# Two heads in one stationary operand: the level loop of a triangular inverse, with X^T in a split order of columns

## The chip, the cores and the metric

The kernel runs on the 8 cores of one Trainium2 chip, two dies of four cores (cores 0 to 3 and 4 to 7). All cores run the same program; each works out the last 128 of the 1,024 tokens in its own window of the sequence. The metric is the device time of one execution in microseconds (us), that of the slowest core. Profiles are of the slowest core of one execution, here core 4. The engines are TensorE (PE; its weight loads are PEld), VectorE (DVE), ScalarE (ACT), GpSimd (POOL) and the DMA queue of SyncE (SP).

## What is computed

One layer: an input projection, a gated delta rule over chunks with four heads (branch A), sliding-window attention (branch B), a merge, and a large sparse feed-forward part. The change lies in one step of branch A, the inverse of a unit lower triangular matrix for each head and chunk:

```python
kb = kc * bt[..., None]
lower = jnp.where(strict, jnp.einsum('nbhid,nbhjd->nbhij', kb, kc) * gam, 0.0)
eye = jnp.eye(CHUNK, dtype=f32)
t_inv = lax.linalg.triangular_solve(eye + lower, jnp.broadcast_to(eye, lower.shape),
                                    left_side=True, lower=True, unit_diagonal=True)
u = jnp.einsum('nbhij,nbhje->nbhie', t_inv, vc * bt[..., None])
w = jnp.einsum('nbhij,nbhjd->nbhid', t_inv, kb * jnp.exp(g)[..., None])
```

The kernel uses tiles of 128 tokens. X, the inverse of I + L, is built by doubling: at level 0 the blocks are 2 by 2, and level s joins two finished blocks of 2^s columns: X becomes X - X low_s X, where low_s is L masked to the lower left blocks of that level. There are 7 levels (0 to 6), 8 tiles and 4 heads.

## The kernel before

The program is written by hand: each engine has its own list of instructions, and semaphores tie them together. Nothing is reordered by a planner; the order of the code is the order in each engine's queue.

The eight tiles are taken in three batches, tiles 0 to 2, 3 to 5, and 6 and 7. A batch begins with the Gram products of the keys (TensorE), which VectorE masks and scales into L. GpSimd masks L into low_s, one 128x512 operation for each tile and level, all four heads at once; the masks of one batch alternate between the buffers lowa and lowb. At level 0 TensorE transposes low_0, and VectorE makes X and X^T from it (lines 1521 and 1522).

Each of the levels 1 to 6 is a chain for each tile:

- TensorE transposes X^T to X (four transposes, line 801; not in level 1) and multiplies low_s X^T (four products, line 651 within the helper `mul`); semaphore lv_s.
- ScalarE copies X and the product, named t, out of PSUM (lines 1173 and 1174); semaphore lv_t1.
- TensorE multiplies X with t for each head; semaphore lv_p.
- VectorE subtracts the product from the right columns of each pair of blocks of X^T, in place, 128x256 (line 1527); semaphore lv_x, for which the next level's transposes wait.

After each level every engine has a list `between` with other work: on VectorE late slabs of the modulation matrix (`late_ada`, line 1303, 32 slabs of 512 KB through three buffers, 13 in the first batch and 19 in the second, each buffer loaded again once VectorE has read it), steps of the scan over tiles, and the softmax of the attention; on TensorE the scan's products, transposes of values and two rows of the modulation (`mod_row`); on GpSimd, between levels, the products kbe and kd and the two `mod_diag` (line 499). Behind the last level of a batch TensorE makes the final products from X^T, which ScalarE copies to u and wT, and the Gram products of the next batch wait for that copy.

Behind the third batch come the last steps of the scan and the output projection of the branches. Its weights w_up are issued by SyncE as soon as value transposes of the last tile are done, and the weights wo only after `av_mm`, the product that reads the last u, since wo overwrites the buffers of the batches. The feed-forward part with its 212 split units follows on wo.

## Time and profile before

| | |
|---|---|
| median of 3 runs | 983.84 us (978.28 to 986.21) |
| the profiled execution | 983.07 us, span of its slowest core 981.2 us |
| spans of the 8 cores | 947.6 to 981.2 us |
| first batch of the level loop | 215 to 282 us |
| second batch | 282 to 350 us |
| third batch | 350 to 409 us |

The profile is read here by stages, not over the whole span: PE is busy for 88% of the span, but the change touches only the 194 us between 215 and 409 us. A timeline row gives the start of a group of equal instructions, how long from the first start to the last end, the instruction, and in brackets the idle time of its engine before it with what ended that. An instruction that overlaps its neighbour shows a duration longer than its step to the next.

### The profile page before, as it was taken

What the parts mean: (1) busy time and instruction counts of PE and PEld (TensorE: products, weight loads), DVE (VectorE), ACT (ScalarE), POOL (GpSimd) and SP (SyncE); (2) the same over time, 40 slices, a digit from 0 to 9 for tenths busy, and PEclk for the clock granted to TensorE, in tenths of its full rate; (3) what the DMA queues carried; (4) which work ended last, traced back from release to release, by engine and by line L of the source; (5) the groups of instructions that cost most, each with busy time, mean ns of one, the idle gap of its engine ahead of it and who ended that gap; (6) DMA issues with size and microseconds to landing.
All of it is one profiled execution on the core that took longest, in us unless ns stands there. A gap on an engine that the chain in (4) does not pass through costs nothing.

```text
span 981.2 us, 11703 instructions; the slowest of 8 cores (947.6 to 981.2 us)
## 1 busy us (share of the span) xinstructions
PE 868.2 (88%) x4401; PEld 654.7 (67%) x4401; DVE 672.5 (69%) x1080; ACT 467.7 (48%) x756; POOL 137.5 (14%) x96
## 2 busy tenths in 40 slices
PE   6099999997999979978989999988999999868986
PEld 2087788556899969835956666666788666545665
DVE  2898693217857853221299957999998877646876
ACT  3143201753544523313244454555777766546765
POOL 0170000029628627000000000000000000000000
PEclk9589999999999989989999999999999999988999
DMA  8940148410453634089589998656699999999993
GB/s 261 324 141 1 43 171 263 167 53 15 114 165 88 172 107 156 17 281 331 206 265 314 318 316 276 202 174 179 206 322 303 322 298 298 249 177 281 318 298 156
DMA packets 62956, 204.82 MB, mean 209 GB/s; under 512 B 5298, under 2 KB 10034, under 8 KB 61748
## 3 DMA queue, kind: packets, MB, share of 16 engines
q1 hardware_dynamic: 62900, 204.08, 67.5%
q8 instruction: 35, 0.57, 0.3%
q14 instruction: 21, 0.17, 0.1%
HBM read 203.53 MB, written 0.52 MB: 208 GB/s over the span
## 4 chain that ended last, share of the span: by engine, by line
PE 47%; DMA 24%; DVE 19%; ACT 4%; POOL 4%; issue 1%; SPq 0%; DVEq 0%; ACTq 0%
DMA raw<-in_v 19%; PE ps L651 9%; PE ps L551 6%; PE ps L552 6%; PE ps L553 6%; PE ps L917 5%; PE ps L657 4%; DVE low_part L1592 3%; DMA ada<-in_adaT 3%; PE ps L863 3%; DVE hot L1683 2%; DMA wo<-in_w_out 2%; PE ps L849 2%; ACT high_part L1229 2%; POOL lowb L522 1%; DVE W L1696 1%
## 5 line engine op out<-in xcount | busy, mean ns | idle before, releaser
L1592 DVE TENSOR_TENSOR low_part<-raw,high_part 128x1024 fp32r<-128x1024 f32 x212 | 256.3, 1221 | 85.8 <-ACT high_part L1229 83.5
L1229 ACT ACTIVATE high_part<-raw 128x1024 fp32r<-128x1024 f32 x212 | 221.7, 1058 | 97.7 <-DMA raw<-in_v 78.2
L551 PE MATMUL ps<-high_part,wthi 128*128 128x512 f32 x256 | 110.3, 431 | 29.2 <-DVE low_part L1592 28.7
L552 PE MATMUL ps<-low_part,wthi 128*128 128x512 f32 x256 | 102.9, 402 | 0.0
L553 PE MATMUL ps<-high_part,wtlo 128*128 128x512 f32 x256 | 102.9, 402 | 0.0
L551 PEld LDWEIGHTS ps<-high_part,wthi 128*128 128x128 f32 x256 | 49.3, 192 | 67.9 <-DVE low_part L1592 35.9
L917 PE MATMUL ps<-raw,h2T 128*128 128x512 f32 x176 | 82.7, 593 | 0.0
L551 PE MATMUL ps<-high_part,h2hi 128*128 128x512 f32 x168 | 74.8, 445 | 4.1 <-DVE low_part L1592 4.1
L551 PE MATMUL ps<-hhi,whi 128*128 128x512 f32 x128 | 51.7, 404 | 26.7 <-DVE hlo L1331 26.7
L553 PE MATMUL ps<-high_part,h2lo 128*128 128x512 f32 x168 | 66.1, 394 | 0.0
L552 PE MATMUL ps<-low_part,h2hi 128*128 128x512 f32 x168 | 65.8, 391 | 0.0
L553 PEld LDWEIGHTS ps<-high_part,wtlo 128*128 128x128 f32 x256 | 49.5, 193 | 11.6
L552 PEld LDWEIGHTS ps<-low_part,wthi 128*128 128x128 f32 x256 | 49.7, 194 | 7.6
L1303 DVE CUSTOM_DVE_ANT_0 XH<-XH,silcb 128x1024 f32<-128x1024 f32 x32 | 50.0, 1596 | 5.1 <-DMA XH<-in_adaT 4.9
L522 POOL TENSOR_TENSOR lowa<-L,masks 128x512 f32<-128x512 f32 x32 | 45.2, 1429 | 58.9 <-DVE L L1516 54.8
L552 PE MATMUL ps<-hlo,whi 128*128 128x512 f32 x128 | 50.9, 398 | 0.0
L553 PE MATMUL ps<-hhi,wlo 128*128 128x512 f32 x128 | 50.8, 397 | 0.0
L651 PE MATMUL ps<-t,X 128*128 128x128 f32 x384 | 48.0, 279 | 1.3 <-ACT t L1174 1.3
L1235 ACT ACTIVATE actg<-ps 128x512 f32<-128x512 f32 x32 | 19.5, 610 | 61.5 <-PE ps L917 50.4
L1527 DVE TENSOR_TENSOR XT<-XT,ps 128x256 f32<-128x256 f32 x48 | 19.2, 417 | 41.8 <-PE ps L651 41.8
L917 PEld LDWEIGHTS ps<-raw,h2T 128*128 128x128 f32 x176 | 32.2, 190 | 23.3 <-issue 21.0
L651 PEld LDWEIGHTS ps<-hot 128*128 128x128 f32 x256 | 32.5, 191 | 22.8 <-DVE hot L1683 18.2
(289 smaller groups left out, 1587.9 us busy)
## 6 DMA issues: line engine op xcount, KB each, us to landing
raw<-in_u SPq DMA_DIRECT2D x128, 512.0 KB, 5.7
raw<-in_v SPq DMA_DIRECT2D x128, 512.0 KB, 20.9
XH<-in_adaT SPq DMA_DIRECT2D x32, 512.0 KB, 4.7
wg<-in_w_own SPq DMA_DIRECT2D x4, 2048.0 KB, 9.4
wq<-in_w_q SPq DMA_DIRECT2D x2, 4096.0 KB, 36.3
ada<-in_adaT SPq DMA_DIRECT2D x3, 2048.0 KB, 22.2
XH<-in_xT SPq DMA_DIRECT2D x2, 2048.0 KB, 14.1
wraw<-in_w_kv SPq DMA_DIRECT2D x4, 1024.0 KB, 17.8
```

The source lines that it names most:

```text
L522: pool.tensor_tensor(low[s % 2][w][:], L[w][:], over_h(level[s]), ALU.mult).then_inc(low_ready, 1)
L551: pe.matmul(o, wh, xh, start=start, stop=False)
L552: pe.matmul(o, wh, xl, start=False, stop=False)
L553: return pe.matmul(o, wl, xh, start=False, stop=stop)
L651: return pe.matmul(o, lhsT, rhs, start=True, stop=True)
L657: mm = pe.matmul(ps[:, bank, :], XH[:, k, o0:T], w[:, :, k, :], start=(k == 0), stop=(k == DC - 1))
L849: mm = pe.matmul(ps[:, half, :], mT[:, k], wo[:, k, half * HALF:(half + 1) * HALF], start=(k == 0), stop=(k == DC - 1))
L863: mm = pe.matmul(ps[:, 4 + b, j * P:(j + 1) * P], wq[k // 4][:, k % 4, n * P:(n + 1) * P], h2T[:, k], start=(k == 4 and j == 0), stop=(k = ...
L917: mm = pe.matmul(ps[:, bank, :], h2T[:, k], raw_of(n)[:, i], start=(k == 0), stop=(k == DC - 1))
L1229: act.activation(high_of(n).rearrange("p a n -> p (a n)"), raw_of(n).rearrange("p a n -> p (a n)"), ACT.Copy).then_inc(part_high, 1)
L1303: dve.tensor_tensor_reduce(slab, slab, c, 1.0, 0.0, ALU.mult, ALU.add, modc[:, b:b + 1]).then_inc(ada_dot, 1)
L1592: dve.tensor_tensor(low_of(i), raw_of(i), high_of(i).bitcast(F32), ALU.subtract).then_inc(low_dve, 1)
```

## The change

In levels 1 to 6, X^T is kept in two halves: XS[:, 0] holds, for the four heads, the columns of the even blocks of the coming level (64 for each head), and XS[:, 1] those of the odd blocks. One stationary operand of 128 columns now holds the 64 even columns of two heads. So a tile's level has two transposes, two products low_s X^T and two products X t, where it had four of each. The even columns of L go into low_s: GpSimd makes it in two operations of 128x128 in place of one of 128x512 (level 0 stays whole, in a buffer of its own, lowz). Of the product t only the two diagonal blocks are wanted, 64 partitions by 2x64 each; ScalarE copies them one by one into t1, whose other blocks are zeroed once by GpSimd, and it copies X's packed half Xe (128x256) in level 1 too.

On VectorE, the first X and X^T (two operations of 128x512 a tile) become two of 128x256, both from PSUM. X^T is no longer updated in place: each level writes it from one of two buffers into the other in the split order of the next level. `new_odds` subtracts the product and writes half of it, and a new copy, `keep_evens`, moves the unchanged half. It stands on VectorE's queue behind the work of `between` and ahead of the `new_odds` of all tiles.

The masks of levels 1 and 2 wait for other values of lv_s than before, since lowz no longer shares a buffer with them.

```diff
@@ GpSimd
+                if before(t) is None:
+                    pool.memset(t1[w][:], 0.0)
                 pool.tensor_tensor(gm[w][:], over_h(ident), over_n(ecol, t), ALU.mult).then_inc(diag_ready, 1)
...
-                    if s >= 2:
-                        pool.wait_ge(lv_s, level_count(t, max(1, s - 2)))
-                    elif s == 1 and before(t) is not None:
-                        pool.wait_ge(lv_s, level_count(before(t), LEVELS - 2))
-                    pool.tensor_tensor(low[s % 2][w][:], L[w][:], over_h(level[s]), ALU.mult).then_inc(low_ready, 1)
+                        pool.tensor_tensor(low0[w][:], L[w][:], over_h(level[s]), ALU.mult).then_inc(low_ready, 1)
+                        return
+                    if s >= 3:
+                        pool.wait_ge(lv_s, level_count(t, s - 2))
+                    elif before(t) is not None:
+                        pool.wait_ge(lv_s, level_count(before(t), LEVELS - 3 + s))
+                    mask = level[s].rearrange("p (b f c) -> p b f c", f=2, c=1 << s)[:, :, 0]
+                    e = None
+                    for q in range(2):
+                        e = pool.tensor_tensor(low[s % 2][w][:, q].rearrange("p (h b c) -> p h b c", h=2, c=1 << s),
+                                               L[w][:, 2 * q:2 * q + 2].rearrange("p h (b f c) -> p h b f c", f=2, c=1 << s)[:, :, :, 0],
+                                               mask.unsqueeze(1).to_broadcast([P, 2, P >> (s + 1), 1 << s]), ALU.mult)
+                    e.then_inc(low_ready, 1)
@@ TensorE
                             pe.wait_ge(lv_x, level_count(t, s - 1))
-                            each_head(2 * w + 1, lambda h, o: pe.transpose(o, XT[w][:, h], ident))
-                        each_head(2 * w, lambda h, o: mul(o, low[s % 2][w][:, h], XT[w][:, h])).then_inc(lv_s, 1)
+                        x = XS[(s - 1) % 2][w]
+                        for q in range(2):
+                            pe.transpose(ps[:, 2 * w + 1, q * P:(q + 1) * P], x[:, 0, q * P:(q + 1) * P], ident)
+                        for q in range(2):
+                            mm = mul(ps[:, 2 * w, q * P:(q + 1) * P], low[s % 2][w][:, q], x[:, 1, q * P:(q + 1) * P])
+                        mm.then_inc(lv_s, 1)
...
-                        each_head(2 * w + 1, lambda h, o: mul(o, X[w][:, h], t1[w][:, h])).then_inc(lv_p, 1)
+                        for q in range(2):
+                            mm = mul(ps[:, 2 * w + 1, (2 + q) * P:(3 + q) * P], Xe[w][:, q], t1[w][:, q])
+                        mm.then_inc(lv_p, 1)
@@ ScalarE
-                        if s > 1:
-                            act.activation(flat(X[w]), ps[:, 2 * w + 1, :], ACT.Copy)
-                        act.activation(flat(t1[w]), ps[:, 2 * w, :], ACT.Copy).then_inc(lv_t1, 1)
+                        act.activation(Xe[w][:].rearrange("p q n -> p (q n)"), ps[:, 2 * w + 1, 0:2 * P], ACT.Copy)
+                        for h in range(2):
+                            hs = slice(h * HALF_P, (h + 1) * HALF_P)
+                            e = act.activation(t1[w][hs, :, hs], ps[hs, 2 * w, 0:2 * P].rearrange("p (q n) -> p q n", q=2)[:, :, hs], ACT.Copy)
+                        e.then_inc(lv_t1, 1)
@@ VectorE
+            def keep_evens(w, s):
+                src, dst = XS[(s - 1) % 2][w], XS[s % 2][w]
...
+                return dve.tensor_copy(split_to(dst, s + 1)[:, 0], even_odd_halves(src[:, 0], s))
+
+            def new_odds(w, s):
+                src, dst, prod = XS[(s - 1) % 2][w], XS[s % 2][w], ps[:, 2 * w + 1, 2 * P:4 * P]
...
-                    dve.tensor_tensor(X[w][:], over_h(ident), low[0][w][:], ALU.subtract)
-                    dve.tensor_tensor(XT[w][:], over_h(ident), by_head(2 * w), ALU.subtract).then_inc(x0_done, 1)
+                    first_x(w, 0)
+                    first_x(w, 1).then_inc(x0_done, 1)
                 for s in range(1, LEVELS):
                     for w, t in enumerate(tiles):
+                        dve.wait_ge(x0_done, t + 1) if s == 1 else dve.wait_ge(lv_x, level_count(t, s - 1))
+                        keep_evens(w, s)
+                    for w, t in enumerate(tiles):
                         dve.wait_ge(lv_p, level_count(t, s))
-                        r = rights(XT[w][:], s)
-                        dve.tensor_tensor(r, r, rights(by_head(2 * w + 1), s), ALU.subtract).then_inc(lv_x, 1)
+                        new_odds(w, s).then_inc(lv_x, 1)
```

VectorE in the second batch, from the last update of level 4 to those of level 5. L1303 is a slab of the modulation matrix, u a step of the scan, vb the scaled values. Before:

```order
L1527 TENSOR_TENSOR XT_101<-XT_101,ps 128x16x16
L1459 TENSOR_TENSOR u_126<-u_126,ps 128x512
L1496 TENSOR_TENSOR vb_115<-ps,small 128x512
...
L1303 ISA XH,modc<-XH,silcb 128x2x512
L1303 ISA modc 128x1
L1527 TENSOR_TENSOR XT_99<-XT_99,ps 128x8x32
L1527 TENSOR_TENSOR XT_100<-XT_100,ps 128x8x32
L1527 TENSOR_TENSOR XT_101<-XT_101,ps 128x8x32
```

After the change:

```order
L1552 TENSOR_TENSOR XS_119<-XS_122,ps 128x8x2x16
L1489 TENSOR_TENSOR u_132<-u_132,ps 128x512
L1526 TENSOR_TENSOR vb_103<-ps,small 128x512
...
L1333 ISA XH,modc<-XH,silcb 128x2x512
L1333 ISA modc 128x1
L1545 COPY XS_120<-XS_117 128x4x2x32
L1545 COPY XS_121<-XS_118 128x4x2x32
L1545 COPY XS_122<-XS_119 128x4x2x32
L1552 TENSOR_TENSOR XS_120<-XS_117,ps 128x4x2x32
L1552 TENSOR_TENSOR XS_121<-XS_118,ps 128x4x2x32
L1552 TENSOR_TENSOR XS_122<-XS_119,ps 128x4x2x32
```

Three copies stand between the last slab and the first of the three updates; in both fences four slabs stand in this place.

GpSimd in the third batch, from the masks of level 2 to those of level 5. Before:

```order
L522 TENSOR_TENSOR lowa_105<-L_93,masks 128x512
L522 TENSOR_TENSOR lowa_106<-L_94,masks 128x512
L499 TENSOR_TENSOR diag_155<-keep,mod 128x1024
L522 TENSOR_TENSOR lowb_108<-L_93,masks 128x512
L522 TENSOR_TENSOR lowb_109<-L_94,masks 128x512
L536 TENSOR_TENSOR kbe_111<-ktok_147,small 128x512
L537 TENSOR_TENSOR kd_139<-ktok_147,more 128x512
...
L522 TENSOR_TENSOR lowa_105<-L_93,masks 128x512
L522 TENSOR_TENSOR lowa_106<-L_94,masks 128x512
L499 TENSOR_TENSOR diag_156<-keep,mod 128x1024
L522 TENSOR_TENSOR lowb_108<-L_93,masks 128x512
L522 TENSOR_TENSOR lowb_109<-L_94,masks 128x512
```

After the change:

```order
L541 TENSOR_TENSOR lowa_111<-L_93,masks 128x128 x2
L541 TENSOR_TENSOR lowa_112<-L_94,masks 128x128 x2
L511 TENSOR_TENSOR diag_161<-keep,mod 128x1024
L541 TENSOR_TENSOR lowb_114<-L_93,masks 128x128 x2
L541 TENSOR_TENSOR lowb_115<-L_94,masks 128x128 x2
L558 TENSOR_TENSOR kbe_99<-ktok_153,small 128x512
L559 TENSOR_TENSOR kd_145<-ktok_153,more 128x512
...
L541 TENSOR_TENSOR lowa_111<-L_93,masks 128x128 x2
L541 TENSOR_TENSOR lowa_112<-L_94,masks 128x128 x2
L511 TENSOR_TENSOR diag_162<-keep,mod 128x1024
L541 TENSOR_TENSOR lowb_114<-L_93,masks 128x128 x2
L541 TENSOR_TENSOR lowb_115<-L_94,masks 128x128 x2
```

The order is the same; each mask is two operations of a quarter of the elements. The diagonal and the four kbe and kd operations stay whole, ahead of the masks of levels 3, 4 and 5.

## Rows read from the trace of the kernel before

**Rows 1.** The page: the profiled span.

```profile
span 981.2 us, 11703 instructions; the slowest of 8 cores (947.6 to 981.2 us)
```

**Rows 2.** Windows of the three batches: engine busy us (count), granted clock, DMA.

```profile
215.00:282.00 67.00, 59.90 (x455) 53.92 (x454) 50.94 (x75) 31.82 (x77) 43.73 (x34) 0.97 0.35 103
282.00:350.00 68.00, 61.65 (x523) 59.78 (x522) 49.36 (x75) 29.54 (x59) 44.38 (x29) 0.96 0.50 140
350.00:409.00 59.00, 55.41 (x409) 51.02 (x409) 22.59 (x50) 20.78 (x40) 26.05 (x20) 0.93 0.28 90
```

**Rows 3.** The chain that ended last: start us, length us, what.

```profile
220.85 3.73 POOL lowa L522 x3
224.58 5.04 POOL lowb L522 x3
...
318.94 4.77 POOL lowa L522 x3
...
341.06 6.46 DMA XH<-in_adaT
...
417.58 18.42 DMA wo<-in_w_out
```

**Rows 4.** Timeline: last X^T updates of levels 1 and 6, batch by batch.

```profile
233.54 0.42 DVE L1527 TENSOR_TENSOR XT<-XT,ps 128x256 f32<-128x256 f32 x1 [0.47 <-PE ps L651]
...
279.83 0.42 DVE L1527 TENSOR_TENSOR XT<-XT,ps 128x256 f32<-128x256 f32 x1 [0.47 <-PE ps L651]
...
303.69 0.42 DVE L1527 TENSOR_TENSOR XT<-XT,ps 128x256 f32<-128x256 f32 x1 [0.47 <-PE ps L651]
...
348.69 1.07 DVE L1527 TENSOR_TENSOR XT<-XT,ps 128x256 f32<-128x256 f32 x3
...
370.93 0.42 DVE L1527 TENSOR_TENSOR XT<-XT,ps 128x256 f32<-128x256 f32 x1 [0.52 <-PE ps L651]
...
404.67 0.42 DVE L1527 TENSOR_TENSOR XT<-XT,ps 128x256 f32<-128x256 f32 x1 [0.91 <-PE ps L651]
```

**Rows 5.** Timeline: a batch's first X, and 24 products in a row.

```profile
276.95 2.84 PE L651 MATMUL ps<-t,X 128*128 128x128 f32 x24
...
292.75 1.81 DVE L1521 TENSOR_TENSOR X<-keep,lowa 128x512 f32<-128x512 f32 x1 [3.22 <-PE ps L793]
```

**Rows 6.** Groups by line and form: count, busy us, mean ns, idle before.

```profile
L1174 ACT ACTIVATE t<-ps 128x512 f32<-128x512 f32 x48 | 28.4, 593 | 21.5 <-PE ps L651 21.5
L1134 ACT ACTIVATE prob<-ps 128x128 f32<-128x128 f32 x4 | 1.0, 277 | 2.5 <-PE ps L713 2.5
L1303 DVE CUSTOM_DVE_ANT_0 XH<-XH,silcb 128x1024 f32<-128x1024 f32 x32 | 50.0, 1596 | 5.1 <-DMA XH<-in_adaT 4.9
L1527 DVE TENSOR_TENSOR XT<-XT,ps 128x256 f32<-128x256 f32 x48 | 19.2, 417 | 41.8 <-PE ps L651 41.8
L1433 DVE TENSOR_TENSOR XH<-XH,cols 128x8 f32<-128x8 f32 x1 | 1.0, 975 | 0.0
L508 POOL TENSOR_TENSOR gm<-keep,small 128x512 f32<-128x512 f32 x8 | 8.1, 1038 | 138.8 <-ACT more L1112 138.8
L499 POOL TENSOR_TENSOR diag<-keep,mod 128x1024 f32<-128x1024 f32 x2 | 3.8, 1899 | 3.1 <-DVE amp L1475 3.1
```

**Rows 7.** Line 1303: shortest, median and longest ns; its loads, landing us.

```profile
L1303 DVE CUSTOM_DVE_ANT_0 XH<-XH,silcb x32: 1207/1226/2295, 241.9 to 354.2; 128x1024 f32<-128x1024 f32 x32
...
DMA to landing us min/median/max: 3.8/4.7/6.5
```

**Rows 8.** Windows around two drops of the granted clock, columns as in Rows 2.

```profile
349.20:355.70 6.50, 6.50 (x32) 6.50 (x33) 5.29 (x10) 2.36 (x6) 0.00 (x0) 0.53 0.64 163
361.00:365.20 4.20, 1.54 (x11) 0.88 (x9) 3.68 (x8) 0.49 (x2) 4.03 (x4) 1.00 0.00 0
365.20:368.80 3.60, 3.52 (x16) 3.42 (x17) 1.18 (x2) 0.60 (x1) 2.98 (x3) 0.55 0.02 5
```

**Rows 9.** Timeline and DMA view: w_up, its issue, its landing, its first use.

```profile
378.57 0.37 SPq L435 DMA_DIRECT2D w_up<-in_w_up  x1
...
DMA to landing us min/median/max: 16.4/16.4/16.4
...
410.27 1.13 PE L818 MATMUL ps<-w_up,swq 128*128 128x512 f32 x2 [0.28 <-ACT wT L1180]
```

More of the change, by code:

```diff
@@ L20 @@
 HALF = 512
+HALF_P = P // 2
 EPS = 1e-6
@@ L194, in work, with packed, split_to @@
             return [at(f"{name}{w}", [P, H, P], O + 32 + 18 * w + 2 * k) for w in range(3)]
-        gm, L, X, XT, t1, low0, low1, kbe, vb = [work(n, k) for k, n in enumerate(
-            ["gm", "L", "X", "XT", "t1", "lowa", "lowb", "kbe", "vb"])]
-        low = [low0, low1]
+        gm, L, low0, kbe, vb = [work(n, k) for k, n in ((0, "gm"), (1, "L"), (5, "lowz"), (7, "kbe"), (8, "vb"))]
+        def packed(name, kb):
+            return [at(f"{name}{w}", [P, 2, P], O + 32 + 18 * w + kb) for w in range(3)]
+        Xe, t1 = packed("Xe", 4), packed("t1", 5)
+        low = [packed("lowa", 12), packed("lowb", 13)]
+        XS = [[at(f"XS{i}{w}", [P, 2, 2 * P], O + 32 + 18 * w + 6 + 2 * i) for w in range(3)] for i in range(2)]
+        XT = [x[:].rearrange("p a n -> p (a n)").rearrange("p (h n) -> p h n", h=H) for x in XS[0]]
+        def split_to(x, s):
+            if s == LEVELS:
+                return x[:].rearrange("p a n -> p (a n)").rearrange("p (h f c) -> p f h c", h=H, f=2)
+            return x[:].rearrange("p f (b e c) -> p e b f c", e=2, c=1 << (s - 1))
         def kept(name, k):
@@ L792, in _ @@
                     pe.wait_ge(low_ready, low_count(t, 0))
-                    each_head(2 * w, lambda h, o: pe.transpose(o, low[0][w][:, h], ident)).then_inc(l0_mm, 1)
+                    each_head(2 * w, lambda h, o: pe.transpose(o, low0[w][:, h], ident)).then_inc(l0_mm, 1)
                 for s in range(1, LEVELS):
@@ L1501, in e_mask, with first_x, half, even_odd_halves @@
                 dve.tensor_tensor(gm[batch_of(t)[2]][:], by_head(bank), over_h(neg), ALU.add).then_inc(gm_done, 1)
-            def rights(x, s):
-                return x.rearrange("p h n -> p (h n)").rearrange("p (b r w) -> p b r w", r=2, w=1 << s)[:, :, 1]
+            def first_x(w, r):
+                def half(x):
+                    return x.rearrange("p h (b f c) -> p h b f c", f=2, c=2)[:, :, :, r]
+                return dve.tensor_tensor(XS[0][w][:, r].rearrange("p (h b c) -> p h b c", h=H, c=2), half(over_h(ident)),
+                                         half(by_head(2 * w)), ALU.subtract)
+            def keep_evens(w, s):
+                src, dst = XS[(s - 1) % 2][w], XS[s % 2][w]
+                if s == LEVELS - 1:
+                    return dve.tensor_copy(split_to(dst, LEVELS)[:, 0], src[:, 0].rearrange("p (h c) -> p h c", h=H))
+                return dve.tensor_copy(split_to(dst, s + 1)[:, 0], even_odd_halves(src[:, 0], s))
+            def new_odds(w, s):
+                src, dst, prod = XS[(s - 1) % 2][w], XS[s % 2][w], ps[:, 2 * w + 1, 2 * P:4 * P]
+                if s == LEVELS - 1:
+                    return dve.tensor_tensor(split_to(dst, LEVELS)[:, 1], src[:, 1].rearrange("p (h c) -> p h c", h=H),
+                                             prod.rearrange("p (h c) -> p h c", h=H), ALU.subtract)
+                return dve.tensor_tensor(split_to(dst, s + 1)[:, 1], even_odd_halves(src[:, 1], s), even_odd_halves(prod, s), ALU.subtract)
+            def even_odd_halves(x, s):
+                return x.rearrange("p (b f c) -> p b f c", f=2, c=1 << s)
             dve.wait_ge(masks_in, 32)
```

## The prediction, made before the changed kernel had run

> **What bounds the kernel now.** I read the page's span [rows 1], then the windows of the three batches, then the chain of waits, then the timeline of each batch. In the windows [rows 2] PE is busy 59.90 of 67, 61.65 of 68 and 55.41 of 59 us: an engine near its limit, with POOL (43.73 and 44.38 us) and DVE (50.94 and 49.36 us) close behind in the first two batches, and neither (26.05 and 22.59 us) in the third. So the third batch is a chain of PE and ACT, and there the removed work counts in full. In the first two, the chain of waits [rows 3] passes through POOL's masks (3.73, 5.04 and 4.77 us for three) and a load of a modulation slab (6.46 us). What follows the batches hangs on their end: the load of wo, 18.42 us on the chain [rows 3], is issued after the last product that reads the buffers. A gain in the batches therefore shifts the rest of the program.
>
> One thing could break that: w_up, issued at 378.57, landed 16.4 us later and was first used at 410.27 [rows 9], a slack of 15.3 us. Its issue sits in level 2 of the last batch, so only what levels 3 to 6 gain eats this slack: about 9 us below. It stays hidden.
>
> **The prices.** TensorE: 24 products take 2.84 us [rows 5], each ending 0.28 after its start, so a step is (2.84 - 0.28)/23 = 0.111 us. A float32 `mul` is two such instructions (24 for three tiles of four heads), 0.222 us; a transpose is one. A tile's level had 4 transposes and 8 `mul`, 0.44 + 1.78 us; now it has half, 0.22 + 0.89. Over 48 tile-levels that is 48 x 0.89 for the products, and 40 x 0.44 less 48 x 0.22 for the transposes (level 1 had none), together 50 us of PE. Only the part on the chain is time.
>
> ScalarE: a copy of 128x512 is 0.59 us, of 128x128 0.28 [rows 6]. By the line through them, 128x256 is 0.38 and each diagonal block (128 elements a partition) 0.28. Two of 0.59 become one of 0.38 and two of 0.28; as a copy overlaps its neighbour by 0.1, 1.1 us become 0.75. Bounds: 0.6 and 0.95.
>
> GpSimd: whole operations cost 1.04 (128x512) and 1.90 (128x1024) [rows 6], or 0.86 for 512 elements and 0.18 for each instruction. A mask undisturbed is 3.73/3 = 1.24 [rows 3]. A half of 128x128 is then about 0.18 + 1.06/4, 0.42 or 0.44, so 0.85 for a tile's level against 1.24. Bounds: 0.31 an instruction (no fixed part), and 1.24 (short runs as dear as a whole mask). The three memsets stand ahead of gm, while PE is still in the projection; nothing.
>
> VectorE: `new_odds` is L1527 with another pattern, 0.42 long, 0.36 a step (1.07 for three [rows 4]). The first X and X^T of a tile were 1.81 and about 0.6 us [rows 5] and become two of 0.42. `keep_evens` is new, 48 times. Its nearest row is again L1527, 0.34 to 0.42, or 1.0 for three tiles. But it reads SBUF only, and such operations stretch beside POOL: L1433, of 8 elements, took 975 ns, and slabs took 2,295 instead of 1,207 ns, while L1527 with its PSUM operand stayed at 417 [rows 6, 7]. Beside kbe and kd (1.04 us each) three copies can take 3.3 us. The Trainium skill ("VectorE: DVE Perf Modes", the perf-mode tier table) lets a float32 copy within SBUF run at twice the rate of a tensor_tensor; by that the three would cost about 0.6 us where POOL is idle, and the sum below would be some 2 us lower. No row here shows such a copy.
>
> **First batch: 6 us.** The masks of level 1 took 5.04 us beside the first X [rows 3], now 2.5; with ACT, a shorter last product and no long first X the last update of level 1, at 233.54 [rows 4], moves up by 4.3. Level 2 waits on DVE: reduction and two slabs beside kbe and kd, whose lengths stay, plus copies of up to 3.3 us: 2.4 given back. Levels 3 to 6 gain shorter slabs beside POOL's shorter masks, and ACT and PE in levels 5 and 6, less 1.0 for copies each time: 4.1 together. Net 6.
>
> **Second batch: 4.5 us.** DVE did nothing but the first X between 292.75 and the first product; three tiles of 2.1 us become three of 0.75, and with the rest level 1's last update, at 303.69 [rows 4], is 6.7 earlier. From there to 349.76 (348.69 + 1.07) DVE sets the pace: 45.7 us with 16 slabs. The mask of level 4 leaves the chain (4.77 us [rows 3]), but slabs and copies take its place: 15 copies, six of them beside kbe and kd, cost 7 to 9 us; shorter stretches of the slabs return 3 to 4, PE waits that vanish 2 to 3. In levels 5 and 6 the fourth slab of a group waits for a buffer freed by the first (4.7 us median, 6.5 at most [rows 7]), so copies add in full. Of 6.7, 2.2 are lost.
>
> **Third batch: 12.5 us.** There the schedule can be followed, in the times of the old trace. Level 1: masks at 365.2, PE at the low clock as now [rows 8], last update at 369.2 + 0.4 instead of 371.35: 1.9 gained. Level 2: scan and values on PE, 1.33; transposes and products 1.33 for two tiles instead of 2.67; ACT 0.9; product 0.6; update at 374, before 377.7. Then POOL binds: a diagonal 1.9 from about 372, masks 1.7, kbe and kd 4.2, masks 1.7, a diagonal 1.9, masks 1.7: level 3's are ready at 375.5, level 4's at 381.2, level 5's at 384.8. Each update follows its mask by 2.5 us: 378, 383.8, 387.3. Level 6 has 2.6 us of PE work ahead (scan, modulation row), then 1.33 + 0.8 + 0.6 + 0.5: 392.7, where it was 405.09 (404.67 + 0.42 [rows 4]). 12.4 gained.
>
> **Clock.** Between 361 and 365.2 PE was busy 1.54 of 4.2 us, and the next 3.6 us ran at 0.55 of 2.4 GHz; behind the wait for level 6 of the second batch it was 0.53 for 6.5 us [rows 8]. With half the products gone, PE pauses more often, and I add 2 us for more of this. A rule of the Trainium skill speaks against this change: "TensorE: Matmul & The Clock Gate", a second HAM failure mode, says that short pauses between groups of matmuls can keep the clock oscillating. What that would make here is the third rival.
>
> **The sum.** 6 + 4.5 + 12.5 - 2 = 21. The profiled execution took 983.07 us, 0.8 under the median of 983.84, so no shift between them is needed: **962 us**, 2.2% less. Chance 0.62.
>
> **The rivals.**
>
> *Deeper, 950 us, 0.08.* Copies at 0.6 us for three everywhere and short masks that let DVE through: 8.5, 8.5 and 15 us. Against it: kbe and kd keep their length.
>
> *DVE and the slabs keep the first two batches, 972 us, 0.17.* Their gains are given back by copies that wait for POOL and by loads that land late: only 12.5 of the third remain, less 2 for the clock, 983 - 10.5. For it: DVE busy 51 of 67 us, and a load of 6.46 us on the chain. Against: 11 us of levels 1 need no slab.
>
> *Clock, 982 us, 0.07.* PE at 1.2 GHz through the levels. In the third batch the PE path of levels 2 to 6 is 5 x 1.77 + 8.75 (work between) = 17.6 us, doubled, less 1.5 of slack behind POOL: 16 lost; in the first batch about 6. 23 - 22 leaves 1. For it: both drops [rows 8] followed pauses. Against: windows as loose as 59.90 of 67 still held 0.97 [rows 2], and levels here are short of PE work only in the second batch, where DVE binds.
>
> *POOL binds and it gets slower, 988 us, 0.06.* Place: the masks. If a half operation with its short runs costs as much as a whole mask, 1.24 us, a tile's level is 2.5 instead of 1.24. In the second batch three tiles need 18 x 2.5 + 3.7 + 2.1 + 6.2 = 57 us undisturbed from 287.8, and with a slab's stretch at each meeting 62 to 67: level 6's masks at 350 to 355, where DVE needs them at 340. That loses 10 with the start's gain gone; the first loses 1, the third keeps 3.5, and 2 to 3 are regained where slabs wait less. From about 1.1 us an instruction the sign turns. Against it: the 0.18 fixed for an instruction [rows 6].
>
> That the change does not do what it says is excluded by the order of instructions shown above.
>
> **Range and chances.** 948 (the deeper case and its rounding) to 978 (rival two with copies at their upper bound). What can be told from no change is about 1%, 9.8 us. Faster by more: 0.62 + 0.08 + 0.14 = 0.84. Within: 0.10. Slower: 0.06.
>
> **What would show it.** A mask operation of 0.40 to 0.45 us and `keep_evens` near 0.3, to 1.0 beside kbe and kd. PE busy in the batches down by 50 us. Between the first X and the last update of level 1: 4, 7 and 2 us less. Level 6 of the third batch about 12 us closer to its start, with PE waiting for POOL in levels 3 to 5. The granted clock of the batches 0.8 to 0.95. wo landing 18 us after its issue as before. Wrong would make it: masks over 0.7 us an instruction; clock under 0.7 in the third batch; or a tail that does not follow, that is, wo issued 21 us earlier but the end not.

## The result, and the profile after

The changed kernel took **954.73 us** (median of 10 runs, 948.59 to 976.11) against 983.14 us (10 runs) for the kernel before on the same chip: ratio **0.9714, 95% interval 0.9679 to 0.9749**, faster by 25 to 32 us. 962 us had been forecast, with 948 to 978 as the range. The same kernel shows another granted clock on another chip or in another set of runs (0.93 or 0.97), so below whole times are compared only within one set of runs, and across sets only the stages of the traces ahead of the wo load.

The profiled execution took 958.01 us. The page of the changed kernel, its span and three groups (busy us, mean ns, idle before them):

```profile
span 956.2 us, 10962 instructions; the slowest of 8 cores (926.0 to 956.2 us)
...
L1333 DVE CUSTOM_DVE_ANT_0 XH<-XH,silcb 128x1024 f32<-128x1024 f32 x32 | 41.3, 1320 | 10.2 <-DMA XH<-in_adaT 10.1
...
L1200 ACT ACTIVATE Xe<-ps 128x256 f32<-128x256 f32 x48 | 18.4, 384 | 47.7 <-PE ps L673 46.8
```

The slabs (now L1333, before L1303 [rows 6]) fell from 1,596 to 1,320 ns in the mean: undisturbed they take 1.2 us in both kernels, and they are stretched less beside GpSimd. But VectorE now waits 10.1 us for their transfers where it had waited 4.9; over all eight cores the mean is 7.7 us, against 3.7 before. The windows of the three batches, columns as in [rows 2]:

```profile
213.00:276.00 63.00, 46.34 (x284) 36.60 (x283) 50.55 (x93) 29.05 (x103) 36.51 (x56) 0.92 0.35 98
276.00:335.00 59.00, 48.54 (x361) 44.57 (x359) 45.96 (x87) 26.91 (x81) 35.42 (x47) 0.91 0.59 157
335.00:385.00 50.00, 43.48 (x300) 38.15 (x301) 29.92 (x70) 18.68 (x54) 20.84 (x32) 0.93 0.40 125
```

PE is busy 138.4 us where it was 177.0 [rows 2], and is no longer the fullest engine of the first batch: VectorE is, with 50.55 of 63. The chain of waits shows it too. The changed kernel, the chain that ended last (start us, length us, what):

```profile
225.68 2.95 POOL lowb L541 x6
...
236.73 8.40 DVE XH L1463
...
266.55 6.73 DMA XH<-in_adaT
...
274.57 6.85 DMA XH<-in_adaT
...
393.51 17.88 DMA wo<-in_w_out
```

Masks, which stood there with 5.04 us for three [rows 3], take 2.95 now. New is an operation of VectorE, L1463, with 8.4 us. wo lands 17.9 us after its issue, before 18.42.

The timelines of all eight cores give the stages: level 1 from the batch's first L to its last update of X^T, then the levels 2 to 6, each to its own last update; "then" is the time to the next batch's first L, in the third batch to the issue of wo. Means over the cores, before and after:

| us | level 1 | 2 | 3 | 4 | 5 | 6 | then |
|---|---|---|---|---|---|---|---|
| first batch, before | 13.9 | 14.6 | 8.6 | 9.6 | 7.7 | 7.5 | 6.8 |
| after | 10.6 | 17.5 | 6.4 | 7.4 | 7.0 | 5.4 | 6.9 |
| second batch, before | 16.5 | 7.1 | 8.5 | 8.9 | 9.8 | 9.7 | 7.8 |
| after | 11.1 | 7.0 | 8.4 | 8.0 | 9.9 | 9.8 | 8.8 |
| third batch, before | 10.9 | 6.3 | 6.3 | 7.6 | 5.9 | 7.6 | 12.5 |
| after | 9.1 | 4.8 | 4.1 | 5.8 | 4.0 | 5.8 | 12.5 |

From the first L to the issue of wo that is 193.9 us before and 170.3 after, **23.6 us less**. Between the two slowest cores it is 197.5 against 172.3, 25.2 us less, as much as the 25.0 between their spans. What follows the issue of wo spreads over 536 to 564 us among the cores of one execution before, and over 536 to 563 after.

One stage grew: level 2 of the first batch. VectorE of the changed kernel, timeline (start us, length us, instruction, idle before):

```profile
234.41 2.29 DVE L1461 TENSOR_REDUCE XH<-prob 128x8 f32<-128x2048 f32 x1
236.73 8.39 DVE L1463 TENSOR_TENSOR XH<-XH,cols 128x8 f32<-128x8 f32 x1
245.16 0.17 DVE L1465 TENSOR_TENSOR XH<-cols,XH 128x8 f32<-128x8 f32 x1
...
247.60 0.69 DVE L1545 COPY XS<-XS 128x256 f32<-128x256 f32 x3
```

And GpSimd on the same core:

```profile
234.12 2.51 POOL L541 TENSOR_TENSOR lowb<-L,masks 128x128 f32<-128x128 f32 x6
236.59 1.05 POOL L558 TENSOR_TENSOR kbe<-ktok,small 128x512 f32<-128x512 f32 x1
237.58 1.04 POOL L559 TENSOR_TENSOR kd<-ktok,more 128x512 f32<-128x512 f32 x1
...
242.57 2.53 POOL L541 TENSOR_TENSOR lowa<-L,masks 128x128 f32<-128x128 f32 x6
250.36 4.65 POOL L541 TENSOR_TENSOR lowb<-L,masks 128x128 f32<-128x128 f32 x6 [5.27 <-PE ps L673]
```

L1463 works on 8 elements a partition, the same kind as L1465 behind it, which took 0.17 us. It came in 0.14 us after a GpSimd operation had begun, and ended as the row of twelve that began with that operation ended, at 245.1. All eight cores show this, with 7.7 to 8.4 us. The reduction ahead of it (L1461) also touches SBUF alone, but reads one tensor; it ran beside GpSimd's masks, took its 2.29 us on every core and left the six masks at 2.51. Nor is the long operation new: before, two of the eight had it. Core 3 of the kernel before:

```profile
239.00 10.63 DVE L1433 TENSOR_TENSOR XH<-XH,cols 128x8 f32<-128x8 f32 x1
249.67 0.17 DVE L1435 TENSOR_TENSOR XH<-cols,XH 128x8 f32<-128x8 f32 x1
```

On the six others, the profiled core among them, the two engines took turns instead and L1433 took 1.0 us [rows 6]: hence level 2 at 13.1 us on six cores and 19.3 on two.

### The profile page after: what moved, and what is told of

It reads as the page before. It is cut to its first block, busy times and chain, and to the rows that moved or that the text cites. A ratio compares the mean times of both kernels' runs of the same rounds, so it can differ in the third digit from the quotient of the medians.

```text
span 956.2 us, 10962 instructions; the slowest of 8 cores (926.0 to 956.2 us)
## 1 busy us (share of the span) xinstructions
PE 828.8 (87%) x3953; PEld 610.9 (64%) x3953; DVE 675.6 (71%) x1128; ACT 459.3 (48%) x812; POOL 114.3 (12%) x147
## 4 chain that ended last, share of the span: by engine, by line
PE 45%; DMA 24%; DVE 21%; POOL 4%; ACT 4%; issue 1%; SPq 1%; DVEq 0%; ACTq 0%; POOLq 0%
DMA raw<-in_v 16%; PE ps L573 7%; PE ps L575 7%; PE ps L574 7%; PE ps L673 6%; PE ps L945 5%; DVE low_part L1645 4%; PE ps L679 4%; DMA ada<-in_adaT 3%; PE ps L891 3%; DVE hot L1736 2%; DMA XH<-in_adaT 2%; DMA wo<-in_w_out 2%; PE ps L877 2%; ACT high_part L1259 1%; DVE XH L1333 1%
## 5 line engine op out<-in xcount | busy, mean ns | idle before, releaser
L1333 DVE CUSTOM_DVE_ANT_0 XH<-XH,silcb 128x1024 f32<-128x1024 f32 x32 | 41.3, 1320 | 10.2 <-DMA XH<-in_adaT 10.1
L573 PEld LDWEIGHTS ps<-hhi,whi 128*128 128x128 f32 x128 | 24.6, 192 | 32.3 <-issue 26.6
L673 PE MATMUL ps<-hot 128*128 128x128 f32 x256 | 35.2, 280 | 9.0 <-DVE hot L1736 8.8
L1200 ACT ACTIVATE Xe<-ps 128x256 f32<-128x256 f32 x48 | 18.4, 384 | 47.7 <-PE ps L673 46.8
## 6 DMA issues: line engine op xcount, KB each, us to landing
wg<-in_w_own SPq DMA_DIRECT2D x4, 2048.0 KB, 10.1
```

The costliest lines, as they stand in the source:

```text
L573: pe.matmul(o, wh, xh, start=start, stop=False)
L673: return pe.matmul(o, lhsT, rhs, start=True, stop=True)
L1333: dve.tensor_tensor_reduce(slab, slab, c, 1.0, 0.0, ALU.mult, ALU.add, modc[:, b:b + 1]).then_inc(ada_dot, 1)
```

## The experiments

The theories. **A**: an operation of VectorE on SBUF alone like L1463, once it has lost against a running row of GpSimd, gets in only when that row pauses, and the change made that loss common. **B**: those 8.4 us are of no account, or of another origin. Two more questions: what TensorE's half of the work was worth, and whether the fourth slab of a level waits for a buffer. A page of the Trainium skill bears on A: "SBUF — State Buffer", section "SBUF: two separate sides", calls the port pair that VectorE and GpSimd share an exclusive lock, held for the whole instruction of whichever started first, and counts a VectorE operation with two SBUF inputs among those that need it. The traces agree that L1463 is one, and that it can be shut out; but it waited here for twelve instructions in a row, not for one of 1 us.

**GpSimd pauses** until the maximum of the window is done:

```diff
                     if s == 3:
+                        if b == 0:
+                            pool.wait_ge(sw_max, 1)
                         for w, t in enumerate(tiles):
```

> The changed kernel, with GpSimd waiting in the first batch for VectorE's last softmax maximum step (sw_max) before kbe and kd of level 3. In the changed kernel VectorE's 128x8 operation L1463 takes 7.7 to 8.4 us on all eight cores, as long as GpSimd runs without a gap; in the kernel before it took 1.0 us on six cores and 10.6 on two. Theory A (GpSimd's unbroken row of operations shuts VectorE out, and level 2 of the first batch waits for it): L1463 falls to about 0.2 us, level 2 of the first batch from 17.5 to 11 to 13 us, kbe and kd stretch to 2 us where slabs meet them, and the whole is 3 to 6 us faster than the changed kernel, a ratio to before of 0.965 to 0.968. Theory B (slabs of 512 KB and their loads set the pace behind it, so the time is only moved): L1463 falls, but slabs wait longer for their loads in the second batch, and the ratio stays at 0.971.

Measured: ratio 0.9585 (0.9493 to 0.9676). L1463 took 0.17 us on all cores, level 2 of the first batch 12.8 us instead of 17.5, level 4 8.0 instead of 7.4; first L to wo 165.9 us, 4.4 less. That is theory A's figure for the stages. The whole time fell by more, with an interval too wide to say by how much.

**The row made longer**: six more products of 128x512 ahead of kbe.

```diff
                     if s == 3:
+                        if b == 0:
+                            for t in range(6):
+                                pool.tensor_tensor((wT + u)[...][:], ktok[t % 3][:], over_n(ekd, t % 3), ALU.mult)
                         for w, t in enumerate(tiles):
```

> The changed kernel, with six more GpSimd products of 128x512 (about 1.05 us each, written where nothing reads before it is overwritten) put directly ahead of the kbe and kd products of the first batch, so that GpSimd's unbroken row there is about 6.3 us longer. Theory A (VectorE's SBUF-only operation is shut out until GpSimd's row ends): the 128x8 operation of the sliding-window maximum, 8.4 us before, takes 14 to 15 us, and level 2 of the first batch grows from 17.5 to about 24 us. Rival B (the long operation is something of its own, or the two engines share the port by turns): it stays at 8 to 9 us, or grows to at most 10, and level 2 stays within 2 us of 17.5.

Measured, timeline of VectorE on core 3 of this kernel:

```profile
234.25 14.37 DVE L1466 TENSOR_TENSOR XH<-XH,cols 128x8 f32<-128x8 f32 x1
248.65 0.17 DVE L1468 TENSOR_TENSOR XH<-cols,XH 128x8 f32<-128x8 f32 x1
```

8.39 became 14.37, 5.98 us for 6 x 1.0 us of added row, and level 2 took 23.5 us. All eight cores show it (13.7 to 14.4). The operation waits for the row's end, whatever its length: theory A is shown by taking the cause away and by making it larger.

**The same pause in the kernel before.**

> The kernel before the change, with the same pause: GpSimd waits for the sliding-window maximum ahead of the kbe and kd products of the first batch. Theory A: on the two cores where the 128x8 operation took 10.6 us it takes under 1 us, on the other six it falls from 1.0 to about 0.2; level 2 of the first batch ends near 12 to 13 us on all eight cores (before 13.1 on six and 19.3 on two). The slowest core was not one of the two, so the kernel's time moves little: ratio 0.990 to 1.002. Then the change with the pause, against before with the pause, shows the change's worth without the accident: about 4 us more than without it. Rival B (the pause helps because it delays GpSimd's later work, not because of the 128x8 operation): level 2 keeps its 13.1 on the six cores, and the ratio falls by the same 1.3% as in the changed kernel.

Measured: no core had the long operation, but on seven of the eight it still took 1.0 us, where 0.2 was expected: it meets the last whole mask, which the pause does not move. Level 2 fell to 10.4 us in the mean, more than expected, since the first slab also ran at 1.2 us there (the row of GpSimd began later). But kbe, kd and the masks behind them moved later too, and met another step. Core 0 of this kernel, GpSimd, then VectorE:

```profile
252.91 3.85 POOL L522 TENSOR_TENSOR lowb<-L,masks 128x512 f32<-128x512 f32 x3
```

```profile
253.24 8.00 DVE L1447 TENSOR_SCALAR prob<-prob,XH 128x256 f32<-128x256 f32 x8
```

The eight scalings of the softmax took 1.0 us each beside whole masks; in the kernel before they took 5.3 us for eight on the same core, in the changed one 3.0. Level 2 gained 4.2 us in the mean and level 3 1.8, but level 4 went from 9.6 to 13.2 and level 5 from 7.7 to 8.2. First L to wo: 193.0 us, 0.9 less than 193.9. Neither theory had seen this; the small net change is as expected for another reason. Pause against pause, the change is worth 193.0 - 165.9 = 27.1 us up to wo, 3.5 more than the 23.6 without; 4 more had been expected. The ratio was 0.9745 (0.9652 to 0.9838), outside both theories, but the kernel before took 1,007 to 1,049 us in this set of runs, at a lower clock (0.93 on one die or both), and none of its ratios is used; the others are 0.9473 (pause and single mask) and 0.9432 (three slabs), both lower than expected.

**The copies moved to ScalarE.**

```diff
-                        keep_evens(w, s)          # VectorE
+                            e = act.activation(split_to(dst, s + 1)[:, 0], even_odd_halves(src[:, 0], s), ACT.Copy)
+                        e.then_inc(lv_e, 1)       # TensorE waits for it
```

> The changed kernel, with the copy of the unchanged half (keep_evens) moved from VectorE to ScalarE, behind ScalarE's copies of the level; TensorE waits for it before the next level. On VectorE the 48 copies took 21.2 us, in rows of three of 0.6 us with GpSimd idle and 1.4 to 2.6 beside it. Theory A (in the first two batches VectorE binds, so the copies count in full there): levels 2 to 6 of these batches fall by 0.6 to 2.6 us each, 9 to 12 us in sum; ratio 0.960 to 0.963. Theory B (in levels 5 and 6 of the second batch the fourth slab's load binds, and in the others ScalarE becomes late, three copies of about 0.5 us a level): under 4 us, ratio 0.968 to 0.971.

Measured: ratio 0.9764 (0.9683 to 0.9844), no gain that shows. First L to wo was 172.9 us, 2.6 more. Level 3 of the first batch was 0.8 us shorter, level 3 of the second 1.5, but level 2 of the second took 14.6 instead of 7.0 us. Core 0 of this kernel, VectorE, then GpSimd, whose six masks are the last of a row that is unbroken from 280.64 on:

```profile
290.68 0.42 DVE L1560 TENSOR_TENSOR XS<-XS,ps 128x256 f32<-128x256 f32 x1 [0.42 <-PE ps L679]
291.02 12.73 DVE L1348 CUSTOM_DVE_ANT_0 XH<-XH,silcb 128x1024 f32<-128x1024 f32 x1
303.68 0.08 DVE L1348 DVE_READ_ACCUMULATOR2_ANT modc<- 128x1 f32 x1
```

```profile
300.14 2.52 POOL L547 TENSOR_TENSOR lowa<-L,masks 128x128 f32<-128x128 f32 x6
```

The slab, 1.2 us of work, was shut out on seven of the eight cores; on core 5 it was not, level 2 took 5.5 us, and the stretch to wo 166.3. So the copies may cost some 4 us (166.3 against 170.3, one core), and with them off VectorE the loss happened elsewhere. Theory B's ratio, 0.968 to 0.971, lies in the interval, but neither theory had the mechanism. The trace does not say why the loss is taken so often here.

**TensorE's halved work issued twice** (each transpose and product of levels 2 to 6, in level 1 the products):

```diff
-                        for q in range(2):
+                        for q in (0, 1, 0, 1):
                             mm = mul(
```

> The changed kernel, with each transpose (level 1's excepted) and each product of the levels issued twice, so that TensorE's number of instructions is that of before while everything else is as changed. Theory A (what TensorE saves counts in the third batch only): there levels 2 to 6 grow by 6 to 9 us in sum, first and second batch by 0 to 3 each, 8 to 12 us in all; ratio 0.979 to 0.984. Theory B (TensorE's savings make nearly all of the gain): 20 us or more, ratio 0.99 and above. The granted clock of the batches should come back from 0.91 to 0.93 towards 0.96.

Measured: ratio 0.9895 (0.9783 to 1.0007), and 188.4 us from the first L to wo, 18.1 more than the changed kernel: about 6.3 in the first batch, 3 in the second, 8.7 in the third. The operation of 8.4 us took 6.7 here, and on core 2 the second batch lost 8 us more, so this is good to 2 us. Of the 23.6 us gained, TensorE's half is worth some 18, with what it does to the clock: well above theory A's 8 to 12, which gave the first batch 0 to 3, and just under theory B's 20. The rest is left to ScalarE, the masks and VectorE together.

**One mask operation for a tile** (128x256) in place of two of 128x128:

```diff
-                    for q in range(2):
-                        e = pool.tensor_tensor(low[s % 2][w][:, q]...
-                    e.then_inc(low_ready, 1)
+                    pool.tensor_tensor(low[s % 2][w][:]..., ALU.mult).then_inc(low_ready, 1)
```

> The changed kernel, with a tile's mask in one operation of four heads by 64 columns (128x256) in place of two of 128x128. The two halves take 0.84 us undisturbed; by 0.18 us fixed for an instruction the one should take 0.65 to 0.70. Theory A (masks are on the path in level 1 of each batch and in levels 3 and 4 of the third): 0.5 us less at each batch's start, 1 us in the third batch, 2 to 3 us in all, ratio 0.968 to 0.970. Theory B (longer operations hold VectorE's copies and slabs up longer, which cancels it): ratio 0.971 or above.

Measured: ratio 0.9674 (0.9612 to 0.9737), 168.4 us to wo, 1.9 less, at the lower edge of theory A's 2 to 3. But level 2 of the first batch gave 2.2 of it, and the reason is not the shorter mask. Core 0 of this kernel:

```profile
235.44 1.10 DVE L1460 TENSOR_TENSOR XH<-XH,cols 128x8 f32<-128x8 f32 x1
236.57 0.96 DVE L1462 TENSOR_TENSOR XH<-cols,XH 128x8 f32<-128x8 f32 x1
```

Here the engines took turns on all eight cores; whether the new timing of the masks brought that about, this run can't say. A single mask costs 0.7 us where a half costs 0.42. Level 2 of the second batch became 2.1 us longer and level 3 1.1 shorter.

**Pause and single mask together.**

> The changed kernel with both the pause of GpSimd in the first batch and one GpSimd mask operation per tile in place of two. Theory A (the two gains are separate, the first from level 2 of the first batch, the second from levels where GpSimd was waited for): first L to the release of the wo transfers 170.3 minus 4 minus 2, so about 164.5 us; ratio 0.950 to 0.965. Rival B (both shorten the same unbroken row): no better than the pause alone, 166 to 167 us.

Measured: 166.3 us to wo, against 165.9 for the pause alone: rival B. With the long operation gone, the shorter masks are worth nothing.

**Three slabs a level at most.**

```diff
-  3: [..., swa_norm, lambda: late_ada(1)],   4: [..., lambda: late_ada(2)],      # first batch
+  3: [..., swa_norm, lambda: late_ada(2)],   4: [..., lambda: late_ada(3)],
-  4: [..., lambda: late_ada(4)],   5: [..., lambda: late_ada(4)],                # second batch
+  4: [..., lambda: late_ada(3)],   5: [..., lambda: late_ada(3)],
```

> The changed kernel, with the late modulation slabs spread otherwise: 2 and 3 in levels 3 and 4 of the first batch in place of 1 and 2, and 3 and 3 in levels 4 and 5 of the second in place of 4 and 4. Theory A (the fourth slab of a level waits 2.2 to 2.4 us for its transfer, since three buffers hold three): both waits go; levels 4 and 5 of the second batch shorten by about 3.5 us each, levels 3 and 4 of the first lengthen by 1.2 to 2.5 each; net 2 to 5 us less, ratio 0.966 to 0.970. Rival B (the transfers set the pace of the slabs wherever they stand): the waits reappear in the first batch, net within 1 us of nothing, ratio 0.971.

Measured: 163.8 us to wo, 6.5 less. The slabs of a level stand ahead of the next level's update, so those of levels 4 and 5 are seen in the stages 5 and 6: in the second batch 9.9 became 6.6 and 9.8 became 7.2, in the first level 4 went from 7.4 to 8.6 and level 6 from 5.4 to 6.2. The transit to the third batch shortened by 1.4. A slab fewer is 1.15 us of each of the two stages; the rest of their gain is waiting. VectorE's group of slabs in this kernel, core 7; the last field is the idle time before them and what ended it:

```profile
L1333 DVE CUSTOM_DVE_ANT_0 XH<-XH,silcb 128x1024 f32<-128x1024 f32 x32 | 42.1, 1342 | 2.4 <-DMA XH<-in_adaT 2.2
```

The changed kernel had 10.1 us there on core 5 (above), of which 2.43 and 2.16 stood ahead of the fourth slabs of levels 4 and 5. These two cores are near the ends of the spread: over all eight the mean of this wait fell from 7.7 to 3.3 us. Theory A, a little over its upper figure of 5. A little of that is luck: on core 5 of this execution the long operation took 0.9 us, worth 0.3 us in the mean at most.

**Pause and slabs together, and the changed kernel beside them**, in two sets of runs:

> The changed kernel with the pause of GpSimd in the first batch and the slabs spread as 2, 3 and 3, 3. Theory A (two separate losses, the pause worth 4 us in level 2 of the first batch, the slabs 6.5 us in the second batch): from the first L to the wo transfers 170.3 minus 10.5, so 159 to 161 us, and about 10 us less than the changed kernel in this call. Rival B (the pause lets GpSimd's kbe and kd row fall beside the added slabs of levels 3 and 4, which then run at 2.0 instead of 1.2 us): 2 to 3 us of it come back, 162 to 163 us.

> The changed kernel itself, unaltered, so that the combined version is compared with it on one chip. Expected: the first L to the wo transfers at 170 to 171 us again, with the 128x8 operation at 7.7 to 8.4 us on nearly all cores, and a ratio inside 0.965 to 0.978. Rival (the ratios of separate calls can't be compared): it comes out beyond 0.960 to 0.982, and then only the stages of the traces are comparable between calls.

Measured: 160.4 us to wo against 169.5, 9.1 less, as in theory A. The long operation was there on seven of the eight cores of the changed kernel. The whole times settle nothing: the comparison rests on two runs of the combined version, 948.40 and 955.63 us, and a single one of the changed kernel, 934.99, which is below both. In that set core 2 of the unaltered changed kernel showed a third place:

```profile
285.38 2.08 DVE L1537 TENSOR_TENSOR XS<-keep,ps 128x256 f32<-128x256 f32 x6 [3.22 <-PE ps L815]
287.37 13.15 DVE L1545 COPY XS<-XS 128x256 f32<-128x256 f32 x3
300.44 1.07 DVE L1552 TENSOR_TENSOR XS<-XS,ps 128x256 f32<-128x256 f32 x3
```

Three copies, 1.6 us elsewhere, took 13.15: level 1 of the second batch was 21.8 us long there. So `keep_evens` itself can be shut out. It happened on one of eight cores there, and on core 5 of the combined version in the next set (13.15 us again).

> The combined version of pause and slabs once more, since the call before had few undisturbed executions. Theory A (the 8 to 10 us gained ahead of the wo transfers reach the end): ratio 0.950 to 0.963, 8 to 12 us under the changed kernel in this call, and again 160 us from the first L to the wo transfers. Rival B (the part behind the wo transfers, 536 to 565 us on single cores, swallows or hides it): the ratio is that of the changed kernel within 0.5%.

> The changed kernel beside it on the same chip: ratio 0.965 to 0.978, 169 to 171 us from the first L to the wo transfers, the 128x8 operation at 7.7 to 8.4 us on seven or eight cores. Rival: under 0.960, in which case the combined version's gain can't be told from it by the whole time.

Measured: **0.9484 (0.9403 to 0.9566)** for the combined version and 0.9701 (0.9638 to 0.9764) for the changed kernel, on one chip at one clock (0.93, the kernel before too); medians 971.66 and 983.09 us. The medians are 11.4 us apart; the ratio 0.9484 rests on the three shortest of six executions (957.21 to 968.96 us) and probably flatters the combined version, since two longer ones (974.36 and 976.15) ran at about the same clock. The intervals are apart by 0.7%, about 7 us, which the 7.5 us between 161.0 and 168.5 us to wo explain; what the middle of the ratios shows beyond that is not explained. The changed kernel had the long operation on six of eight cores here, fewer than expected, hence 168.5 and not 169 to 171. So in one of the two sets the combined version is faster than both kernels, in the other the whole times can't tell.

## Why the prediction came out as it did

**Right as a whole, by steps of which several missed.** 954.73 lies in the range and on its side. 23 us less 2 were forecast; the stages gave 23.6, and the whole time about 28. The remaining 4 are not placed. Behind the issue of wo the mean over the cores fell from 552.4 to 546.5 us, but on the two slowest cores only from 563.6 to 562.7, and the cores of one execution are 27 us apart there. The total came near because the misses below went both ways, and that is luck in part.

*The prices.* GpSimd's half mask: 0.42 us (2.51 for six), as forecast, and so the rival in which masks bind at 988 us had no footing. VectorE's copy: 0.69 us for three where GpSimd is idle, 0.20 to 0.24 a step, where I had put 1.0. I had set beside my sum a rule of the Trainium skill ("VectorE: DVE Perf Modes", the perf-mode tier table), a copy at twice the rate of a tensor_tensor; by that rule, 0.6 us, the trace agrees. Beside masks three copies take 1.45, beside kbe and kd 2.61, and 3.21 in the version with the pause, near the 3.3 of the bound. ScalarE, changed kernel on core 5:

```profile
358.14 0.38 ACT L1200 ACTIVATE Xe<-ps 128x256 f32<-128x256 f32 x1 [2.79 <-PE ps L673]
358.42 0.54 ACT L1203 ACTIVATE t<-ps 64x128 f32<-64x128 f32 x2
358.98 0.38 ACT L1200 ACTIVATE Xe<-ps 128x256 f32<-128x256 f32 x1
```

358.98 - 358.14 is 0.84 for a tile, against my 0.75. TensorE: 38.6 us less busy in the windows, not 50. The removed instructions are as many as I counted (442 in the windows, 448 by count), so the term that was mis-sized is the price. The 0.111 us of a step came from 24 in a row; rows of four and two each carry the 0.28 us of a last end, and the mean clock is lower. That these two make up the 11 us is argued, not measured.

*First batch, forecast 6, measured 7.5 in the mean and 5.9 against the cores that had no long operation before.* A sum with two errors that cancel. Level 1 gave 3.3, not 4.3. Level 2 was to give back 2.4 for copies; it gave back 4.4 from 13.1, and not for copies, which took 0.69: the step that failed is "reduction and two slabs beside kbe and kd, whose lengths stay". I had the 975 ns of L1433 in [rows 6] and took it for a stretch of the usual size; the same line on core 3 showed 10.63. Once L1463 had waited the row out, slabs and copies ran with GpSimd idle, which is why level 2 lost 4.4 and not 8. Levels 3 to 6 gained 7.2 where I had 4.1. With TensorE's work issued twice they take 32.7 us, against 26.2 changed and 33.4 before, so 6.5 of the 7.2 go with TensorE's half, 3.2 of them in levels 3 and 4. Here the step failed that left levels 3 and 4 to slabs and masks, and counted TensorE in levels 5 and 6 only.

*Second batch, forecast 4.5, measured 5.1 with the transit.* Level 1 gave 5.4, not 6.7. Of the 6.7, only 3 x (2.1 - 0.75) = 4.05 was worked out; the other 2.65 stands there without its terms. That the copies ahead of its first update are to blame can be ruled out: with them on ScalarE the first update followed the first X by the same 3.6 us. ScalarE's 0.84 is part of it; the rest is not placed. With TensorE's work issued twice level 1 is 2.2 us longer on seven of the eight cores, so TensorE had a share in what it did give. Then VectorE set the pace, as forecast, and the fourth slab waited, as forecast; but levels 2 to 6 lost nothing (43.2 us against 43.9), where I had 2.2 lost; the transit lost 1.0. TensorE's transposes still waited for GpSimd's masks there, 2.16 and 1.77 us on core 5.

*Third batch, forecast 12.4, measured 10.9.* The time was near, the mechanism was not. (The forecast's own terms for level 6 add up to 393.1, not 392.7, so it should have said 12.0.) "Then POOL binds" is the step that failed. The masks came when forecast: counted from the first L, those of levels 3, 4 and 5 were ready at 15.1, 21.0 and 24.5 us, forecast 15.0, 20.7 and 24.3. But TensorE came later than I had it, and in levels 1 to 6 waited only 0.3 us for GpSimd, in level 1. The margin is thin: in levels 3 to 5 the last mask was ready 0.3 to 0.7 us before the product that reads it. The chain that ended last, changed kernel, levels 4 and 5:

```profile
364.33 3.32 PE ps L673 x16
367.65 0.22 PE ps L825 x2
367.87 0.46 PE ps L673 x4
368.35 0.39 ACT Xe L1200
368.90 0.27 ACT t L1203
369.20 0.38 ACT Xe L1200
369.75 0.28 ACT t L1203
370.08 1.60 PE ps L673 x12
371.68 0.22 PE ps L825 x2
```

TensorE and ScalarE hand the chain to each other, and the blocks of 3.32 and 1.60 us are mostly TensorE's other work: the scan and the rows of the modulation. I had let that work fill TensorE's waits for GpSimd; it stands in the chain instead. This agrees with the experiments: TensorE's work doubled cost 8.7 us in this batch, and the shorter mask gained nothing in its levels 2 to 6 (24.5 us with either).

*Clock, forecast 2 us.* The windows of the batches had 0.91 to 0.93 after 0.93 to 0.97. Around the start of the third batch (346.5 to 357 us) it was 0.84, and 1.00 in each of seven windows between 357.2 and 385. Changed kernel, windows, columns as above:

```profile
346.50:357.00 10.50, 8.30 (x55) 7.44 (x54) 6.27 (x15) 2.90 (x10) 6.17 (x10) 0.84 0.00 0
367.40:370.60 3.20, 2.94 (x21) 2.44 (x21) 0.45 (x2) 2.17 (x7) 3.20 (x5) 1.00 0.97 251
```

So TensorE ran at its 2.4 GHz through the levels that the rival of the clock had at 1.2. The rule that was weighed there, short pauses between groups of matmuls (the Trainium skill, "TensorE: Matmul & The Clock Gate", the second HAM failure mode), did not come to bear in these levels: the trace shows 1.00 there, with waits for ScalarE of 0.23 to 0.25 us between the groups. What the lower mean costs is inside the stages and was not measured alone.

*The tail* followed: wo is issued 23.6 us earlier, counted from the first L, and lands 17.9 us after its issue. w_up stayed hidden: its first use, at 386.20, waits 0.28 us, and for ScalarE. The rival of DVE and the slabs (972) had its loads that land late, and its copies gave less trouble than it asked for.

## What to carry to other kernels

Before the cost of an operation is read from a mean or from one core, read it on all cores: an operation of 0.17 us that takes 1.0 on six cores and 10.6 on two is a race for a resource, and a change that moves the work beside it can lose that race everywhere. A long unbroken row on GpSimd can be such a trap for VectorE operations whose operands all lie in SBUF: here for an operation on two tensors, a slab and a copy, not for a reduction. In the changed kernel a pause of that row, where VectorE's short chain comes, was cheaper than the loss (4.4 us gained); in the kernel before it moved masks onto the softmax and gained 0.9. So read what the pause moves. And a buffer ring of three serves groups of three: a fourth in a row pays for a transfer.

## What the runs showed of the hardware

VectorE's operations on SBUF alone with two tensors in (the slabs among them), its copies and its scalings met GpSimd's two-input products in two ways. In one the engines took turns: each operation of either ended about when the other's had (VectorE's of 0.17 us took 1.0, a slab of 1.2 took 2.05, GpSimd's of 1.04 took 2.0). In the other VectorE got nothing until GpSimd's row ended: 7.7 to 8.4, 10.6, 12.7, 13.15 and, with the row made longer, 14.4 us. Operations of VectorE that read PSUM kept their 0.42 us beside GpSimd, and the reduction of 2,048 elements its 2.29. Which way it goes I could not find: before the change, the operation began 0.31 us after the third mask of three on core 3 and 0.32 us after it on core 0, and the one took 10.63 us and the other 1.00. The timelines of GpSimd, core 3, then core 0, of the kernel before:

```profile
236.22 3.76 POOL L522 TENSOR_TENSOR lowb<-L,masks 128x512 f32<-128x512 f32 x3
```

```profile
237.44 3.76 POOL L522 TENSOR_TENSOR lowb<-L,masks 128x512 f32<-128x512 f32 x3
```

The third mask begins at 238.69 and 239.90, and VectorE's operation at 239.00 and 240.22. No experiment here decides what tells these two apart.
